# A hybrid decoder layer: separate PSUM sequences in the LRU branch, the first unit in halves, other random priorities

**Profiler page.** The page is one execution under the profiler, slowest core; times in us unless marked ns, Lnnn a source line. Parts: engine busy times, 40 slices in busy tenths (PEclk is TensorE's granted clock), DMA queues, the critical chain, the costliest instruction groups (busy, mean ns, idle before and its releaser), DMA issues.

```text
span 1688.1 us, 24738 instructions; the slowest of 8 cores (1672.5 to 1688.1 us)
## 1 busy us (share of the span) xinstructions
PE 1608.5 (95%) x7955; PEld 774.5 (46%) x8058; DVE 994.4 (59%) x1480; ACT 781.7 (46%) x1247; POOL 675.5 (40%) x687
## 2 busy tenths in 40 slices
PE   4999999999978998999999999999999999999997
PEld 3744444444434554445445454444444444444443
DVE  3955545267757554757577543367578555545774
ACT  3544444122145665657767753335445444442111
POOL 2276766321023444535354353322012767663000
PEclk9999999999999999999999999999999999999999
DMA  9322233879884735763200276274445322238342
GB/s 199 102 45 44 45 50 54 149 199 191 206 177 103 120 68 88 142 131 72 59 22 15 71 149 195 54 225 78 142 138 123 45 44 39 44 61 152 100 146 104
DMA packets 109790, 176.77 MB, mean 105 GB/s; under 512 B 47584, under 2 KB 59872, under 8 KB 107616
## 3 DMA queue, kind: packets, MB, share of 16 engines
q0 software_dynamic: 31680, 62.40, 24.8%
q1 hardware_dynamic: 77984, 112.79, 23.5%
HBM read 185.64 MB, written 41.94 MB: 135 GB/s over the span
## 4 chain that ended last, share of the span: by engine, by line
PE 86%; DVE 4%; DMA 4%; issue 3%; ACT 1%; POOL 1%; POOLq 0%; DVEq 0%; ACTq 0%
PE bank L795 83%; DMA W<-f_w 1%; DMA RW<-w_g 1%; DVE XC L1543 1%; DMA WS<-f_w 1%; PE bank L1019 1%; DMA XW<-w_xqT 1%; DVE n1HB L1003 0%; DMA LW<-w_lru_in 0%; PE bank L1716 0%; PE bank L1719 0%; DVE SUM L1119 0%; PE bank L1748 0%; DVE T L1625 0%; DVE XC L1585 0%
## 5 line engine op out<-in xcount | busy, mean ns | idle before, releaser
L795 PE MATMUL bank<-hTh,WS 128*128 128x512 f16 (+1 forms) x1648 | 355.6, 361 | 2.2 <-DVE WS L1092 1.1
L1148 DVE TENSOR_TENSOR EV<-bank,EV 128x512 f32<-128x512 f32 x249 | 169.1, 689 | 188.6 <-ACT EV L811 106.5
L795 PE MATMUL bank<-SUM,WS 128*128 128x512 f16 x996 | 243.3, 379 | 2.7 <-ACT EV L811 2.0
L795 PEld LDWEIGHTS bank<-hTh,WS 128*128 128x128 f16 x1648 | 162.1, 99 | 165.2 <-issue 4.7
L795 PE MATMUL bank<-W,HID 128*128 128x512 bf16 x987 | 218.7, 379 | 1.7 <-DMA W<-f_w 0.3
L811 ACT ACTIVATE EV<-bank 128x512 f32<-128x512 f32 x259 | 152.0, 593 | 125.4 <-PE bank L795 117.9
L994 POOL TENSOR_TENSOR stat<-stat,cst 128x1 f32<-128x1 f32 x81 | 60.3, 747 | 343.1 <-DVE stat L993 341.7
L811 ACT ACTIVATE EV<-EV 128x512 f32<-128x512 f32 x166 | 104.0, 628 | 161.7 <-DVE EV L1148 161.6
L1103 POOL TENSOR_TENSOR WS<-WS 128x512 f16<-128x512 f16 x136 | 158.4, 1166 | 28.3 <-DVE WS L1092 17.8
L795 PEld LDWEIGHTS bank<-W,HID 128*128 128x128 bf16 x1012 | 98.9, 98 | 120.0 <-issue 0.8
L795 PEld LDWEIGHTS bank<-SUM,WS 128*128 128x128 f16 x996 | 97.0, 98 | 121.2 <-issue 5.5
(11 more groups left out here) (221 smaller groups left out, 2458.8 us busy)
## 6 DMA issues: line engine op xcount, KB each, us to landing
WSB<-f_w POOLq DMA_DIRECT2D x78, 256.0 KB, 4.2
W<-f_w POOLq DMA_DIRECT2D x44, 256.0 KB, 5.4
X<-x SPq DMA_DIRECT2D x16, 512.0 KB, 7.1
XR<-x SPq DMA_DIRECT2D x16, 512.0 KB, 4.8
park<-XR SPq DMA_DIRECT2D x16, 512.0 KB, 4.2
gate_scr<-GU SPq DMA_DIRECT2D x64, 128.0 KB, 2.8
GIN<-gate_scr SPq DMA_DIRECT2D x8, 1024.0 KB, 6.7
X<-park SPq DMA_DIRECT2D x16, 512.0 KB, 5.6
```

Of the source, the lines that this page charges most:

```text
L795: ins = e.matmul(out_ap, l, r, start=(start and i == 0), stop=(stop and i == n - 1), skip_group_check=skip)
L1148: dve(lambda g: g.tensor_tensor(e.ap, banks[bank][:, :], e.ap, ALU.add), [hbk[bank]] + e.hs, e.hs, TB)
```

**Old kernel.**

| | before |
|---|---|
| time, median of 3 (lowest to highest) | 1687.8 us (1687.46 to 1690.51) |
| the profiled execution's own time / span of its slowest core | 1689.62 / 1688.1 us |
| spans of the eight cores | 1672.5 to 1688.1 us |
| granted TensorE clock, mean of each core | 0.991 to 0.995 |
| TensorE / VectorE / ScalarE / GpSimd busy | 95% / 59% / 46% / 40% |
| TensorE busy, 420 to 500 us | 69.25 of 80 us |
| 500 to 600 us | 89.76 of 100 us |
| 600 to 700 us | 91.83 of 100 us |
| 700 to 800 us | 94.74 of 100 us |
| 800 to 900 us, 900 to 1000 us | 97.64, 98.57 of 100 us |

**Task.**

```python
u = h @ w_in[l]                       # h = rmsnorm(x); x_lru and g_lru are slices of u
xc = causal_depthwise_conv(x_lru, conv_w[l], conv_b[l])   # 4 taps
r = sigmoid(xc_blocks @ w_r + b_r); i = sigmoid(xc_blocks @ w_i + b_i)
log_a = -LRU_C * r * softplus(-lam)
a = exp(log_a); bx = sqrt(-expm1(2.0 * log_a)) * (i * xc)
h_t = a_t * h_{t-1} + bx_t            # a scan along the sequence
y_lru = (hl * gelu(g_lru)) @ w_lru_o[l]
...
merged = gates[..., :D] * y_ret + gates[..., D:] * y_lru
x = x + merged @ w_out[l]
```

**Patch.** Two switches that the program already had are turned on, and 35 of the 120 seeds are others (positions 1, 28 to 75 in part, 90, 91 and 102).

```diff
-LSPLIT = False
-HALF0 = False
+LSPLIT = True
+HALF0 = True
...
-SEEDS = [304, 332, 332, 35, 35, ...]
+SEEDS = [304, 204, 332, 35, 35, ...]
```

More of the change, by code:

```diff
@@ L611 @@
 LEAD2 = 3
-SEEDS = [304, 332, 332, 35, 35, 989, 989, 989, 749, 749, 187, 187, 19, 19, 19, 19, 19, 19, 708, 708, 708, 708, 708, 708, 122, 122, 122, 109, 109, 109, 109, 109, 109, 109, 109, 109, 109, 109, 109, 109, 109, 109, 451, 451, 451, 526, 526, 526, 109, 109, 109, 109, 109, 109, 205, 205, 205, 109, 109, 109, 796, 796, 796, 132, 132, 132, 132, 132, 132, 822, 990, 544, 945, 954, 954, 178, 178, 178, 280, 395, 415, 114, 967, 862, 354, 710, 710, 144, 144, 144, 63, 144, 144, 627, 627, 627, 161, 161, 161, 844, 844, 844, 109, 109, 109, 135, 135, 135, 733, 733, 733, 557, 557, 557, 882, 882, 882, 109, 109, 109]
+SEEDS = [304, 204, 332, 35, 35, 989, 989, 989, 749, 749, 187, 187, 19, 19, 19, 19, 19, 19, 708, 708, 708, 708, 708, 708, 122, 122, 122, 109, 403, 403, 109, 989, 778, 611, 611, 80, 80, 415, 415, 415, 109, 109, 451, 736, 595, 724, 329, 924, 924, 109, 109, 559, 109, 776, 680, 971, 205, 109, 109, 109, 504, 796, 796, 132, 132, 132, 54, 140, 132, 745, 745, 309, 721, 17, 17, 199, 178, 178, 280, 395, 415, 114, 967, 862, 354, 710, 710, 144, 144, 144, 597, 597, 144, 627, 627, 627, 161, 161, 161, 844, 844, 844, 871, 109, 109, 135, 135, 135, 733, 733, 733, 557, 557, 557, 882, 882, 882, 109, 109, 109]
 JIT = 3000.0
```

**Estimate beforehand.** TensorE, busy 95% of the span, was taken to bound the kernel. From 1687.8 us, minus 10 at the entry, plus 4 for weight loads, minus 2 for new priorities, gave about 1680 us, range 1669 to 1692 us.

**Effect.** Run time stayed within half a per cent, up by 0.26%.

The changed kernel took 1694.1 us against 1689.3 us (medians of 11 runs each, taken in turn): ratio 1.0026, 95% interval 1.0018 to 1.0033. It is slower by 4 to 5 us. Measured once more, beside the last experiment, the ratio was 1.0017 (1.0006 to 1.0029). The first four kernels of the experiments ran on a chip on which some of the cores had a lower granted clock in most executions, of the kernel before too (1703.9 us there), so they are read by ratio and by the cores with the higher clock.

A forecast was written before the change was run, and what follows sets the result against it.

The forecast's parts named there:

- The gate products are ready near 472 us, and the wait shrinks by about 6 us.: Entry to the mixers: halves ready the first gate product near 472, not 475.8 us; gelu products fill; about 6 us gained.
- Some 3 to 4 us come from the clock.: Gate and gelu products behind the entry wait: if the clock stays up, they gain some 3 to 4 us.
- 4 us are given back to the loads of retention's weights.: Behind the entry, TensorE waits again for retention's weights, at 509.54 us for 5.18 us: 4 us of gain lost.
- 10 less 4: Entry gain of about 10 us from wait and clock, less 4 us given back at the loads of retention's weights.
- The new priorities bring a further 2 us, uncertain in sign.: Reordering from about 420 to 1000 us, where 38 us are left idle: a further 2 us gained, sign uncertain.
- this way to the other side: First waits move fully onto weight loads; 8 us of short waits after 500 us; end near 1695 us; slower: 0.22.

The follow-up runs named there:

- the last experiment: Changed kernel with three VectorE scans put later, behind what TensorE waits for, TensorE's and ScalarE's order kept: 1686.0 us, ratio 0.9981 to the kernel before.
- The first four kernels of the experiments: Kernel before with new seeds only (1.0164), switches only (1.0171), gelu products moved forward only (0.9999); changed kernel with one scan moved (0.9917, not used).

**Why the prediction was wrong.**

**The main cause.** The change gains a little at the entry to the mixers: TensorE's loss in the first 60 us, counted from the first input product of the LRU branch, falls from 17.5 us to 13.7 us in one trace and to 16.1 us in another (means of the eight cores). It loses more behind the entry: between 60 and 480 us TensorE's loss rises from 20.8 to 26.2 us. The order drawn by the new seeds together with the new PSUM sequences puts scans and convolution steps on VectorE ahead of what TensorE needs next. With TensorE's order untouched and only three VectorE scans, and at one place GpSimd's cast and product, moved, the changed kernel fell from 1691.9 to 1686.0 us on the same chip, from 1.0017 to 0.9981 of the kernel before. The stretch of the mixers fell from 661.6 to 655.4 us, where the kernel before took 657.0 us. Some 5 us of that are the scans', more than the 3.2 us by which the change had lengthened this stretch.

**"The gate products are ready near 472 us, and the wait shrinks by about 6 us."** Half right. The gelu products did fill the gap, and TensorE's wait for the convolved first unit fell from 7.88 to 3.76 us. But the halves brought nothing early: VectorE worked on both in turn, with the normalization among them, and cast both at the end, so that the gate products came 10.83 us after the first LRU product instead of 11.50. A split into halves shortens a chain only if the order finishes one half first.

**"Some 3 to 4 us come from the clock."** Wrong twice. A wait of 3.76 us remained, and the eight gelu products behind the gate products still took 0.41 us each, at the 1.2 GHz level; the granted clock of 470 to 485 us rose only from 0.77 to 0.83. And there was less to win: before, the four gate and sixteen gelu products took 5.79 us together (475.81 to 481.60 us), and 20 products at the pace of the 32 full-clock ones that took 7.07 us are 4.4 us. At most 1.4 us could come from the clock there, on the core whose rows the prediction used.

**"4 us are given back to the loads of retention's weights."** The kind was right. In the changed order the wait of 5.18 us for the load of w_g is gone, and one of 3.26 us for w_qk, whose load is now issued late, stands in its place. In the old order with the gelu products moved forward and nothing else, the ratio was 0.9999 (0.9986 to 1.0011): by the load of w_g the whole gain was gone. In the changed kernel the entry was worth 1.4 to 3.8 us, where 10 less 4 were predicted.

**"The new priorities bring a further 2 us, uncertain in sign."** This is the step that failed. The priorities are not a small term: with the new seeds alone the kernel took 1.0164 of the time before, with the switches alone 1.0171, some 28 and 29 us each; together 4 to 5 us. New sequences or seeds re-draw some 500 us of order on five engines. The prediction took a sum of local gains over an order that no longer exists, and gave the re-draw 2 us of gain where it lost 5.4 us (26.2 less 20.8). The prediction had named this way to the other side, 8 us of short waits after 500 us with an end near 1695 us, but counted on it less. The end came close to that; its other half, that the first waits move onto the loads in full, came true only in part.

What stays open: the mean core span grew by 5.7 us. Of these, 3.2 us lie in the stretch of the mixers. The rest, 0.9 us ahead of it and 1.6 us behind the first score of cross-attention, was not explained. Nor was it tried how much of the waits is the order itself and how much the lengthening of VectorE's operations beside GpSimd.

**What to carry to other kernels.**

In a program whose order comes from a scheduler with random priorities, a switch and its seeds are one change: price it by the whole stretch that is re-ordered, and hold the order fixed by hand to learn what a local edit is worth. A filled wait pays only up to the next thing that the fill doesn't move, here a weight load issued 29.8 us after the first LRU product with the fill and without it. Where TensorE waits on an in-order engine, look at what stands in front of the operation it needs: moving three scans with slack behind them shortened the stretch by some 5 us here without touching a matmul, and moving one of them too little gained nothing.

**What the runs showed of the hardware.**

VectorE's operations with two inputs in SBUF and GpSimd's lengthen each other. A convolution step on VectorE took 1.28 us alone. Beside GpSimd products two of them took 4.75 us, in the changed kernel with one scan moved, and three took 6.78 us, with three scans moved. GpSimd's product into MU beside those three took 3.32 us, and 2.36 us in the changed kernel while VectorE was idle.

A scan on VectorE started at 721.46 us in the changed kernel and took 4.49 us. GpSimd's two products ran from 721.30 to 723.78 us, and from there to the scan's end are 2.17 us, about what an undisturbed scan takes (2.35 us). So it stood still until GpSimd was done. The Trainium skill, "SBUF — State Buffer", section "Who interferes with whom", says that a VectorE instruction with two SBUF inputs contends with a GpSimd instruction that reads SBUF, and that the port pair they share is an exclusive lock. The trace agrees with that, by the 2.17 us; the lock itself is not seen in it. The scan waited for the second product too, which began only at 722.52 us.
